# The delta stage of a decoder step: sample states as moving columns, mask work placed between halves, limits loaded in the stage before

**Profiler page.** One profiled execution on the slowest core, in us unless ns is written; L12 is line 12 of the kernel. 1 busy time (PEld: TensorE's weight loads), 2 busy tenths in 40 slices (PEclk: granted clock), 3 DMA queues, 4 the chain that ended last, 5 costly groups with the idle time before them and its releaser, 6 DMA issues. The chain is left out here.

```text
span 2677.6 us, 39466 instructions
## 1 busy us (share of the span) xinstructions
PE 2488.0 (93%) x15136; PEld 1795.8 (67%) x15136; DVE 1429.3 (53%) x2698; ACT 699.5 (26%) x1334; POOL 698.2 (26%) x613
## 2 busy tenths in 40 slices
PE   8999998899888899688889997999999999999999
PEld 5455555788644444355568785787888888888887
DVE  4556654466256664144327343368778777762132
ACT  3434322133244656233321213212101001000000
POOL 0001010122034443443313210215233233311530
PEclk9999998799899999798989999999999999999999
DMA  6011112312522112877653303431111111123344
GB/s 227 26 52 34 45 52 62 141 47 65 155 77 58 24 38 68 296 241 257 225 208 109 113 16 126 158 99 41 48 40 40 48 32 48 46 86 109 137 150 92
DMA packets 205100, 263.56 MB, mean 98 GB/s; under 512 B 58673, under 2 KB 135090, under 8 KB 204530
## 3 DMA queue, kind: packets, MB, share of 16 engines
q1 hardware_dynamic: 182874, 188.97, 22.5%
q0 software_dynamic: 16928, 60.96, 6.4%
q10 hardware_dynamic: 5112, 11.13, 1.3%
HBM read 227.38 MB, written 37.81 MB: 99 GB/s over the span
## 5 line engine op out<-in xcount | busy, mean ns | idle before, releaser
L3605 PE MATMUL tr_bank<-ahead_turned,ahead_main 128*128 128x272 f32 x1056 | 249.2, 392 | 0.0
L3666 PE MATMUL tr_bank<-tr_early,ahead_turned 128*128 128x272 f32 x1056 | 242.3, 392 | 0.0
L3605 PEld LDWEIGHTS tr_bank<-ahead_turned,ahead_main 128*128 128x128 f32 x1056 | 200.6, 190 | 41.4
L3666 PEld LDWEIGHTS tr_bank<-tr_early,ahead_turned 128*128 128x128 f32 x1056 | 200.6, 190 | 41.4
L1119 PE MATMUL front_wide<-front_w_nat,front_x 128*128 128x512 f32 (+1 forms) x576 | 224.2, 546 | 0.0
L1119 PEld LDWEIGHTS front_wide<-front_w_nat,front_x 128*128 128x128 f32 x576 | 109.4, 190 | 107.5 <-issue 95.7
L3351 POOL TENSOR_TENSOR tr_early<-tr_early,tr_small 128x1088 f32<-128x1088 f32 x22 | 54.7, 2487 | 382.0 <-DVEq L4145 382.0
L1103 PE MATMUL front_acc<-front_x,front_w_c 128*128 128x364 f32 (+1 forms) x480 | 150.5, 473 | 0.0
L1956 POOL TENSOR_SCALAR pa_s_win<-pa_s_win,pa_sums 128x640 f32<-128x640 f32 (+4 forms) x64 | 104.1, 1641 | 173.3 <-DVEq L2073 173.3
L1103 PEld LDWEIGHTS front_acc<-front_x,front_w_c 128*128 128x128 f32 x480 | 92.5, 193 | 57.0 <-issue 3.5
L2620 PE MATMUL ns_cc<-ahead_turned,ns_wab 64*64 64x256 f32 x2048 | 121.7, 398 | 3.6 <-issue 3.0
(11 more groups left out here) (620 smaller groups left out, 4813.1 us busy)
## 6 DMA issues: line engine op xcount, KB each, us to landing
ahead_main<-in_cache_kv SPq DMA_DIRECT2D x136, 256.0 KB, 4.1
ahead_turned<-in_w_down SPq DMA_DIRECT2D x40, 704.0 KB, 4.5
ahead_main<-in_w_up SPq DMA_DIRECT2D x44, 512.0 KB, 4.8
ahead_main<-in_cache_kv POOLq DMA_DIRECT2D x80, 256.0 KB, 4.7
ns_last<-in_cache_kv POOLq DMA_DIRECT2D x40, 256.0 KB, 4.9
ahead_main<-in_cache_memT POOLq DMA_DIRECT2D x2, 4096.0 KB, 16.1
tr_early<-in_cache_memV POOLq DMA_DIRECT2D x2, 4096.0 KB, 13.7
front_w_c<-in_w_chan SPq DMA_DIRECT2D x12, 512.0 KB, 3.5
```

What stands on the lines that cost most here:

```text
L3605: mm = pe.matmul(out[:, h, :], w[:, k, :], b[:, k, cols], start=(k == 0), stop=(k == KD // 2 - 1))
L3666: mm = pe.matmul(out[:, h, :], w[:, f_, :], b[:, f_, cols], start=(f_ == 0), stop=(f_ == FH - 1))
```

**Old kernel.**

| what | value |
|---|---|
| time, median of 3 runs | 2691.38 us (2682.26 to 2692.33) |
| profiled execution, its own time | 2680.3 us |
| its span in the profile | 2677.6 us, granted TensorE clock 0.965 |
| TensorE busy, VectorE busy | 93%, 53% of the span |
| 453 to 487 us (stage start, tile 8) | TensorE 22.16 us busy, VectorE 15.75, clock 0.67 |
| 487 to 560 us (pair 0, samples) | TensorE 65.42 us busy, VectorE 38.80, clock 0.79 |
| 560 to 600 us (pair 1) | TensorE 36.51 us busy, VectorE 24.54, clock 0.99 |
| turn of the sample results (L437, L439) | 0.63 and 0.60 us |

**Computes.**

```python
def _gated_delta(q, k, v, beta, g, s0):
    ...
    gc = jnp.cumsum(chunk(g), axis=-1)
    ...
    diff = gc[..., :, None] - gc[..., None, :]
    decay = jnp.where(causal, jnp.exp(jnp.where(causal, diff, 0.0)), 0.0)
    kb = kc * bc[..., None]
    a_mat = jnp.where(strict, jnp.einsum('bnhid,bnhjd->bnhij', kb, kc) * decay, 0.0)
    rhs = jnp.concatenate([vc * bc[..., None], kb * jnp.exp(gc)[..., None]], axis=-1)
    sol = lax.linalg.triangular_solve(jnp.eye(C, dtype=f32) + a_mat, rhs, left_side=True,
                                      lower=True, unit_diagonal=True)
    u, w = sol[..., :dv], sol[..., dv:]
    qk = jnp.einsum('bnhid,bnhjd->bnhij', qc, kc) * decay
    q_dec = qc * jnp.exp(gc)[..., None]
    ...
    def step(S, xs):
        u_c, w_c, qd_c, qk_c, kd_c, gl_c = xs
        v_new = u_c - jnp.einsum('bhck,bhkv->bhcv', w_c, S)
        o_c = jnp.einsum('bhck,bhkv->bhcv', qd_c, S) + jnp.einsum('bhij,bhjv->bhiv', qk_c, v_new)
        S = S * jnp.exp(gl_c)[..., None, None] + jnp.einsum('bhck,bhcv->bhkv', kd_c, v_new)
        return S, o_c
```

**Change tried.**

- The limits of the decay arguments are loaded in the front, into a tensor that lives beyond it.
- Each product of w and q with a sample state now has the 16 columns of w and q as weights and the state's 128 columns as moving data. Four samples share a bank, at partitions 0, 32, 64 and 96; a product with zeros clears the bank first. ScalarE and GpSimd write w and q by samples for it. All of them stand before the first level's products, and the result, copied in two pieces, is brought to tokens by products with columns picked from the identity.
- The decay arguments are split in two halves; VectorE does the second half between Y and Z of the next level. In pair 0 it does the sample outputs and the first spread and state update later than before, and the last two state updates at the end of pair 0, not in pair 1. In tile 8 the level-2 Y and Z change places with the arguments and matrix of tile 1.

```diff
@@ -91,7 +91,7 @@
     SAMPLE, PAIRS = 8, 4
     LO, HI = slice(0, 64), slice(64, P)
     with Stage(nc, "delta") as st:
-        lim = st.sb("lim", [P, 4, P])
+        lim = tail.limits
         level = st.sb("level", [P, 7, P // 2])
         norm_w = st.sb("norm_w", [P, P])
         gc, ex = tail.decay_sums, tail.decay_exps
...
         bsel = st.sb("bsel", [SAMP, NB])
-        back = st.sb("back", [P, H, 2, SAMP])
+        back = st.sb("back", [P, 2, H, P])
+        wqs = st.sb("wqs", [P, H, NB, 2, NT])
+        pick = st.sb("pick", [P, 2, 32])
...
             @block.sync
             def _(sp):
-                sp.dma_start(lim[:, :, :], io["gm_lim"]).then_inc(const_here, 16)
                 sp.dma_start(level[:, :, :], io["gm_level"]).then_inc(level_here, 16)
...
 
-                def sample_states(h0):
-                    if h0 == 0:
+                def sample_states(k):
+                    out = o_bank if k else w_bank
+                    if k == 0:
                         pe.wait_ge(w_ready[1], 1)
                         pe.wait_ge(qd_ready[1], 1)
                         pe.wait_ge(ss_here, 64)
-                    for h in range(h0, h0 + 2):
-                        for b in range(NB):
-                            t = slice(b * NT, (b + 1) * NT)
-                            out = w_bank[:, hd(h)].rearrange("p (w t) -> p w t", w=2)[:, :, t]
-                            mm = pe.matmul(out, ss[:, h, b, :], wq[1][:, h, :, t], start=True, stop=True)
+                        pe.wait_ge(cleared, 1)
+                    pe.matmul(out[:, :], full[0][:, 0, :], full[0][:, :, :].rearrange("p a b -> p (a b)"), start=True, stop=True)
+                    for h in range(H):
+                        for g in range(4):
+                            b = 4 * k + g
+                            mm = pe.matmul(out[32 * g:32 * g + 2 * NT, hd(h)], wqs[:, h, b, :, :].rearrange("p w t -> p (w t)"), ss[:, h, b, :], start=True, stop=True)
                     mm.then_inc(sw_done, 1)
 
                 def sample_turn():
-                    pe.wait_ge(back_ready, 1)
-                    for h in range(H):
-                        pe.transpose(w_bank[0:SAMP, hd(h)], back[:, h, 0, :], ident[:, :])
-                    for h in range(H):
-                        mm = pe.transpose(o_bank[0:SAMP, hd(h)], back[:, h, 1, :], ident[:, :])
+                    pe.wait_ge(pick_ready, 1)
+                    pe.wait_ge(back_ready, 2)
+                    for w, out in enumerate((w_bank, o_bank)):
+                        for k in range(2):
+                            mm = pe.matmul(out[32 * k:32 * k + 32, :], pick[:, w, :], back[:, k, :, :].rearrange("p a b -> p (a b)"), start=True, stop=True)
                     mm.then_inc(back_turned, 1)
 
...
@@ -481,14 +484,12 @@
                     first(b)
                     if p == 0:
                         sample_states(0)
+                        sample_states(1)
                     elif p > 1:
                         state_products(a - 2)
                     for l in range(1, N):
                         y_product(a, l)
                         y_product(b, l)
-                        if l == 1:
-                            if p == 0:
-                                sample_states(2)
...
                     act.wait_ge(w_done[s], nth(t) + 1)
-                    act.activation(wq[s][:, :, 0, :], heads_of(a_bank[s]), ACT.Copy).then_inc(w_ready[s], 1)
+                    if t == SAMPLE:
+                        for h in range(H):
+                            w = act.activation(wqs[:, h, :, 0, :], a_bank[s][:, h * P:h * P + SAMP].rearrange("p (b t) -> p b t", b=NB), ACT.Copy)
+                        w.then_inc(w_ready[s], 1)
+                    else:
+                        act.activation(wq[s][:, :, 0, :], heads_of(a_bank[s]), ACT.Copy).then_inc(w_ready[s], 1)
...
                             else:
-                                act.wait_ge(sw_done, 2)
-                                act.activation(back[:, :, :, :].rearrange("p a b c -> p (a b c)"), w_bank[:, :], ACT.Copy).then_inc(back_ready, 1)
+                                for k, bank in enumerate((w_bank, o_bank)):
+                                    act.wait_ge(sw_done, k + 1)
+                                    act.activation(back[:, k, :, :].rearrange("p a b -> p (a b)"), bank[:, :], ACT.Copy).then_inc(back_ready, 1)
...
-                    pool.tensor_tensor(wq[s][:, :, 1, :], gT[:, 0:4, cols(t)], er_of(t)[:, :, :], ALU.mult).then_inc(qd_ready[s], 1)
+                    if t == SAMPLE:
+                        n = t * P
+                        for h in range(H):
+                            q = pool.tensor_tensor(wqs[:, h, :, 1, :], gT[:, h, n:n + SAMP].rearrange("p (b t) -> p b t", b=NB),
+                                                   er_of(t)[:, h, 0:SAMP].rearrange("p (b t) -> p b t", b=NB), ALU.mult)
+                        q.then_inc(qd_ready[s], 1)
+                    else:
+                        pool.tensor_tensor(wq[s][:, :, 1, :], gT[:, 0:4, cols(t)], er_of(t)[:, :, :], ALU.mult).then_inc(qd_ready[s], 1)
...
 
-                def arguments(t):
+                def lower_arguments(t):
                     n, own, m = fill_at["gc", t], 4 * t, 1 if t == SAMPLE else 0
                     dve.wait_ge(er_ready, nth_front(t) + 1)
                     r = r_bank[n % 2]
                     for h in range(H):
                         dve.scalar_tensor_tensor(bm_of(t)[:, h, :], r[:, hd(h)], gc[:, own + h:own + h + 1], lim[:, 2 + m, :], ALU.subtract, ALU.max)
+
+                def upper_arguments(t):
+                    n, own, m = fill_at["gc", t], 4 * t, 1 if t == SAMPLE else 0
+                    r = r_bank[n % 2]
                     for h in range(H):
                         op = dve.scalar_tensor_tensor(dec_of(t)[:, h, :], r[:, hd(h)], gc[:, own + h:own + h + 1], lim[:, m, :], ALU.subtract, ALU.min)
                     dve.drain()
                     dve.sem_inc(arg_ready, 1)
                     dve.sem_inc(ring_free, 1)
+
+                def arguments(t):
+                    lower_arguments(t)
+                    upper_arguments(t)
...
                 dve.sem_inc(cleared, 1)
-                dve.wait_ge(const_here, 16)
+                dve.wait_ge(tail.limits_here, 16)
                 arguments(8)
                 dve.wait_ge(ex_ready, 1)
                 dve.tensor_tensor(ex[:, 0, :].rearrange("p (t h) -> p t h", h=H), ex[:, 0, :].rearrange("p (t h) -> p t h", h=H), gates[:, :, 24:28], ALU.mult)
@@ -863,33 +885,34 @@
                 dve.wait_ge(level_here, 16)
                 take_y(8, 1)
                 take_z(8, 1)
+                take_y(8, 2)
                 arguments(1)
+                take_z(8, 2)
                 matrix(1)
-                take_y(8, 2)
-                take_z(8, 2)
                 scores_out(8)
+                for w in range(2):
+                    pick_of = ident[:, :].rearrange("p (g w t) -> p g w t", g=4, w=4)
+                    q = dve.tensor_copy(pick[:, w, :].rearrange("p (g t) -> p g t", g=4), pick_of[:, :, w, :])
+                q.then_inc(pick_ready, 1)
...
                 dve.wait_ge(bsel_here, 16)
                 for p in range(PAIRS):
                     a, b, c, d = range(2 * p, 2 * p + 4)
                     more = p < PAIRS - 1
                     take_z(a, 0)
                     take_z(b, 0)
-                    if p == 1:
-                        sample_state(6)
-                        sample_state(7)
                     if p > 1:
                         new_values(a - 2)
                     for l in range(1, 6):
-                        if p == 0:
-                            if l == 2:
-                                sample_values()
-                            if l == 3:
-                                sample_outputs()
-                                spread(0)
-                            if l == 4:
-                                sample_state(0)
+                        if p == 0 and l == 2:
+                            sample_values()
                         take_y(a, l)
                         take_y(b, l)
+                        if p == 0 and l == 3:
+                            sample_outputs()
+                        if more and l == 3:
+                            upper_arguments(c)
+                        if more and l == 5:
+                            upper_arguments(d)
                         take_z(a, l)
                         take_z(b, l)
...
                             values_out(b)
                             if more:
-                                arguments(c)
+                                lower_arguments(c)
                         if l == 3:
+                            if p == 0:
+                                spread(0)
                             if more:
                                 matrix(c)
                             if p == 0:
                                 spread(1)
```

(11 more changed lines are left out.)

**Forecast.** The chain through TensorE and VectorE was taken to set the delta stage's time, a barrier passing gains on; 2.8 + 6.3 - 2 + 1.6 + 2 + 2.3 = 13 us gave 2678 us, between 2666 and 2691.

**After the run.** Change in run time: -0.94%.

| | before | changed |
|---|---|---|
| median of the runs compared | 2688.6 us (4 runs, 2682.26 to 2692.33) | 2664.07 us (4 runs, 2658.37 to 2664.57) |
| ratio, 95% interval | | 0.9906 [0.9886, 0.9926] |
| profiled execution, its own time and span | 2680.3, 2677.6 us | 2663.97, 2662.3 us |

The account below looks back on a forecast made before the run.

Parts of the forecast that it names:

- The limits: Start of the delta stage: VectorE's 4.37 us wait for the limits shrinks until ScalarE's exponentials end, about 2.8 us gone.
- The overlap of the four column groups: Sample states: 32 products of 128 columns take 2.3 us if four column groups overlap, 9.0 one after another; overlap assumed.
- The sample states and their turn: Delta stage: new products for the states take 4.5 us for 10.8, 6.3 gone; the turn gives 2 us back.
- The split: Delta stage: the other five splits save at most VectorE's 0.45 us idle between Y and Z, 2.3 us in all.
- The two state updates that moved ahead: Delta stage: a 2.23 us wait stands behind two state updates that move ahead; 2 us of it go.
- The sample work behind Y in pair 0: Third level: TensorE's 2.44 us wait for Y behind sample work shrinks by 1.6 us, since spread values come later.

**Why the direction was right and the gain twice the forecast.**

The kernel fell from 2688.6 to 2664.07 us, ratio 0.9906 [0.9886, 0.9926], 25 us by the ratio; forecast were 13 us and a time of 2678, with 2666 as the lower bound. The main cause is that two parts of the change in the delta stage were each worth more than was reckoned. The sample states in their new form gave 8.9 us (4.8 to 12.9) when changed alone, and 5.6 us went by the ratios when they alone were put back, where 4.3 were forecast (6.3 less 2 for the turn). The split of the decay arguments gave 2.7 us in pair 1 and 2.7 in pair 2, where 0.9 in each were forecast; with the halves together again the kernel took 2669.44 us, 7.3 us of the gain by the ratios (0.9933 against 0.9906). The intervals of these ratios overlap with that of the changed kernel, so 5.6 and 7.3 are rough.

- **The limits, forecast 2.8 us: right.** From the stage's first product to VectorE's first arguments the time fell from 5.54 to 2.79 us. VectorE still waits 1.63 us there, for ScalarE, as the forecast said.
- **The overlap of the four column groups, taken on trust: right.** With all four samples of a bank in one group a run of products took 3.67 us, with four groups 1.07.
- **The sample states and their turn, forecast 6.3 less 2 us: too small.** The sum took the old runs at their lengths but left out what runs beside them. TensorE was busy all through the old first level of pair 0, with 16 moving columns to each load of 128x128 weights, and the granted clock fell to the 1.2 GHz level while it did so, in all three traces of a kernel with the old form: the second of the two runs of products took 6.7 to 7.0 us against 3.75 at best for the first, and the products behind it took 1.97 us where they take 1.15 at 2.4 GHz. In all six traces of kernels with the new form (128 moving columns) the clock was 1.00 in that level. It took 7.5 and 7.9 us where TensorE did not idle and the column groups were four, against 14.5 and 15.2 in the kernel before, so about 7 us, not 6.3, went there. The turn was priced at 2 us more and costs 0.85 (1.91 us against 1.06): its products overlap in two column groups, four instructions of 512 columns in 1.05 us, where two alone take 1.12. So the sum lacked two things, the clock in the old first level and the overlap in the turn.
- **The split, forecast at most 0.45 us each: wrong, the step of the forecast that failed.** The bound was VectorE's idle time between Y and Z, on the reasoning that what VectorE does between them can save no more than the gap it fills. (Y is the masked product that VectorE hands to TensorE's next product, Z what it makes of that one.) But TensorE waited 1.69 us for Y. In the changed kernel it waits 0.23, and its later products come earlier too, among them those that VectorE waited for after Z. In pair 1 VectorE had idled 0.45 us before Z and 0.66 before the new values, in the kernel before:

```profile
571.30 1.15 PE L342 MATMUL delta_z<-delta_Y,delta_X 64*64 64x64 f32 x32 [1.69 <-DVE delta_Y L792]
...
572.03 0.89 DVE L787 TENSOR_TENSOR delta_Z<-delta_Z,delta_z 128x256 f32<-128x256 f32 x2 [0.45 <-PE delta_z L342]
573.58 0.69 DVE L797 TENSOR_TENSOR delta_vn<-delta_u,delta_w 128x512 f32<-128x512 f32 x1 [0.66 <-PE delta_w L313]
```

  In the changed kernel the new values follow Z without a wait:

```profile
557.11 1.15 PE L343 MATMUL delta_z<-delta_Y,delta_X 64*64 64x64 f32 x32 [0.23 <-DVE delta_Y L814]
...
558.64 0.75 DVE L809 TENSOR_TENSOR delta_Z<-delta_Z,delta_z 128x256 f32<-128x256 f32 x2 [0.22 <-issue]
559.38 0.69 DVE L819 TENSOR_TENSOR delta_vn<-delta_u,delta_w 128x512 f32<-128x512 f32 x1
```

  From the lower half of the arguments to the matrix it is 5.56 us against 6.92 (from 555.61 to 561.17, before from 568.45 to 575.37). So a split is worth 1.35 us there; with the halves together again pairs 1 and 2 grew by 2.68 and 2.69 us, two splits each, 5.4 us for these four in place of 1.8. In pair 0 the two splits gave nothing: with the halves together TensorE waited 3.7 us in levels 3 and 5, with the split 4.3, for Y less, and more for a state update and for the spread values (the new values laid out by sample), and the way from Z of level 2 to Z of level 4 took 13.06 us together and 13.53 split, at clock 1.00 in both.
- **The two state updates that moved ahead, forecast 2 us: right.** From the first products of pair 1 to those for its first Z it takes 2.41 us, before 4.59.
- **The sample work behind Y in pair 0, forecast 1.6 us: no gain shows.** TensorE's waits in levels 3 to 5 of pair 0 add up to 4.2 us in the kernel before and 4.5 in the changed one (3.9 with this work alone put back): the 2.44 us for Y of level 3 went, and 1.89 for the spread values and 1.25 for a state update came. What the new places are worth through the clock stays open.
- **The order in tile 8, no term in the sum.** Since its second Y stands ahead of the arguments of tile 1, it takes 5.3 us from the products for that Y to those for that Z, in both traces of the changed kernel, before 6.0 in both: 0.75 us.
- **The clock of pair 0 in one execution, no term in the sum either.** The same changed kernel took 59.9 us for pair 0 in one execution, at clock 0.89 with an idle stretch of 1.8 us, and 51.9 in another, at 1.00. The kernel before took 65.6 and 70.7, at 0.79 and 0.73. The Trainium skill ("TensorE: Matmul & The Clock Gate", Part 1) says that activity releases the lower clock and that the same kernel shows different counts of slow products from run to run. The traces agree with the second, by 59.9 against 51.9 us; with the first the old first level does not agree, where TensorE was busy for 15.22 of 15.22 us and lost the clock. Each low stretch of pair 0 that began behind the first level began right behind a wait of TensorE of 1.2 to 2.5 us, in eight of the nine traces, while the ninth, the changed kernel's second, had waits of up to 1.89 us and kept 1.00. So shorter waits may have helped the clock too, which no run separates. Of the mean gain of pair 0, 12.3 us over two traces each, the part that is the new states' steady effect is known only as closely as the timing of the states alone, 4.8 to 12.9 us; the rest is open between the order of the work and chance.

Added up from what was measured part by part, 2.75 us for the limits, 8.9 for the states, 5.4 for the splits in pairs 1 and 2, 2.2 for the updates and 0.75 for tile 8 are 20 us, at the lower end of the measured 20 to 31; with the 5.6 us that went when the states alone were put back they are 17. What is missing is not assigned to a part: it lies within the uncertainty of the states' timing and in the clock of pair 0.

**What to carry to other kernels.**

When two engines hand work to each other, a move that lets one start earlier is worth the other's wait for it, as far as that wait shrinks (1.35 us here), and not the gap that the moved work happens to fill (0.45). But follow both engines until one waits for nothing that moved: in pair 0 the wait only changed its cause. Price a product with few moving columns and full weight loads with the granted clock of what runs behind it, and swap the operands so that the long side moves; small weights at different column groups then overlap. Profile one kernel twice before a sum of a few microseconds is read from the difference of two traces.

**What was not expected of the hardware.**

- A TensorE that the profile shows as 100% busy lost the clock: 15.22 us busy of 15.22, granted clock 0.67, in the level with 16 moving columns.
- Adding 5.2 us of products (one column group for four) left pair 0 at 58.3 us, clock 0.97, while the kernel with the shorter products took 59.9 us at 0.89 in one execution: the clock can hide a change of that size.
- The rest of the program behind the delta stage is the same work in all the kernels and took 1989 to 2001 us in the traces, so a single pair of executions does not show a gain of 10 us.
